# One-column activations that place ScalarE's table loads in an encoder layer

## The edit

Four activations of one column are added. They read `eps` and write a column of `spare` that nothing reads: a root at the head of each `post_norm`, ahead of its waits; a sigmoid behind the root in the second `post_norm`; and a silu behind the root of the norm before the feed-forward part. Each stands ahead of the first activation of its table set, so that the compiler's load stands there too.

```diff
+        spare = sb(top, "spare", [P, 4])
...
             def post_norm(n, name, last, gain):
                 done = bank_done(name, last)
+                nc.scalar.activation(spare[:, n:n + 1], eps[:], ACT.Sqrt)
                 if n:
                     act.wait_ge(S["m_summed"], 5)
                 for b in range(4):
...
                     if b == 0:
                         token_root(2 * n + 1, 6 if n == 0 else 4)
+                        if n:
+                            nc.scalar.activation(spare[:, 2:3], eps[:], ACT.Sigmoid)
...
             token_root(2, 7)
+            nc.scalar.activation(spare[:, 3:4], eps[:], ACT.Silu)
             round_chunk(AT[("up", 2)])
             act.wait_ge(S["m_spread"], 2)
             copy(rffn[:], ps[:, 7, 0:TOK]).then_inc(S["rffn_ready"], 1)
```

## What the kernel has to compute

```python
def rms_norm(x, g):
    xf = x.astype(jnp.float32)
    y = xf * lax.rsqrt(jnp.mean(xf * xf, axis=-1, keepdims=True) + EPS)
    return (y * g.astype(jnp.float32)).astype(x.dtype)

    # encoder_layer
    h = rms_norm(x, ln_mix_pre)
    z = h @ w_in
    ...                                   # pooling and softmax attention
    mix = jnp.concatenate([pool_out, attn_out], axis=-1) @ w_out
    x = x + rms_norm(mix, ln_mix_post)
    h = rms_norm(x, ln_ffn_pre)
    f = (jax.nn.silu(h @ w_gate) * (h @ w_up)) @ w_down
    x = x + rms_norm(f, ln_ffn_post)
    e = p @ w_ple_proj
    g = jax.nn.sigmoid((x @ w_ple_gate + b_ple_gate).astype(jnp.float32)).astype(x.dtype)
    return x + e * g
```

## Where the time went without the edit

| | |
|---|---|
| time, median of 2 runs | 403.69 us (401.43 and 405.96) |
| profiled execution, its own time | 400.83 us |
| its span on the slowest core | 399.3 us (all cores 395.2 to 399.3) |
| busy share: TensorE, VectorE, ScalarE, GpSimd | 92%, 62%, 53%, 52% |
| chain that ended last | PE 64%, DVE 10%, DMA 9%, ACT 7%, issue 6% |
| the root's table loads, both in that chain | 1.28 us at 164.69 us, 1.28 us at 367.20 us |
| longest TensorE entry of that chain | 176.69 us, from 184.16 to 360.9 us |

### One profiled run, no edit

One profiled execution on the slowest core, in us unless ns is written; L12 is line 12 of the kernel. 1 busy time (PEld: TensorE's weight loads), 2 busy tenths in 40 slices (PEclk: granted clock), 3 DMA queues, 4 the chain that ended last, 5 costly groups with the idle time before them and its releaser, 6 DMA issues.

```text
span 399.3 us, 7850 instructions; the slowest of 8 cores (395.2 to 399.3 us)
## 1 busy us (share of the span) xinstructions
PE 366.3 (92%) x2760; PEld 350.6 (88%) x2760; DVE 247.9 (62%) x300; ACT 211.2 (53%) x319; POOL 208.4 (52%) x130
## 2 busy tenths in 40 slices
PE   7887996698999997698999999999999999997996
PEld 7787885577787997698999999999999999996995
DVE  2565688388887116593856665666665666565846
ACT  3766372498996028364455445444344444447561
POOL 0438864643688205204868755655655655448090
PEclk9899999899999999598999999999999999999899
DMA  6489624600000398402565566546566556664002
GB/s 189 143 266 292 193 71 103 211 28 0 3 0 2 110 278 268 136 2 94 170 231 191 194 222 206 170 162 202 177 201 194 176 163 200 198 185 154 2 2 105
DMA packets 18646, 58.87 MB, mean 147 GB/s; under 512 B 2224, under 2 KB 4912, under 8 KB 18480
## 3 DMA queue, kind: packets, MB, share of 16 engines
q1 hardware_dynamic: 18032, 57.95, 45.9%
q10 hardware_dynamic: 576, 0.42, 0.4%
HBM read 56.26 MB, written 1.05 MB: 144 GB/s over the span
## 4 chain that ended last, share of the span: by engine, by line
PE 64%; DVE 10%; DMA 9%; ACT 7%; issue 6%; POOL 2%; SPq 1%; DVEq 0%; ACTq 0%; POOLq 0%
PE ps L329 62%; DMA xr<-in_xt 5%; DVE sqsum L1133 3%; DMA raw<-in_weights 3%; PE ps L335 3%; ACT prob L819 1%; ACT whi L707 1%; DVE negmax L1081 1%; POOL rope L1241 1%; ACT L711 1%; ACT h L707 1%; POOL wlo L1230 1%; DVE k_a L1020 1%; ACT pt L707 1%; DVE q_a L1050 1%
## 5 line engine op out<-in xcount | busy, mean ns | idle before, releaser
L1230 POOL TENSOR_TENSOR wlo<-raw,whi 128x1024 fp32r<-128x1024 f32 x65 | 162.1, 2502 | 128.2 <-ACT whi L707 128.1
L329 PE MATMUL ps<-xg,whi 128*128 128x256 f32 x832 | 151.0, 282 | 0.0
L329 PEld LDWEIGHTS ps<-xg,whi 128*128 128x128 f32 x832 | 129.1, 190 | 0.0
L707 ACT ACTIVATE whi<-raw 128x1024 fp32r<-128x1024 f32 (+1 forms) x100 | 99.1, 1002 | 46.9 <-PE ps L329 33.3
L329 PE MATMUL ps<-xg,wlo 128*128 128x256 f32 x416 | 113.1, 282 | 0.0
L957 DVE TENSOR_TENSOR wlo<-raw,whi 128x1024 fp32r<-128x1024 f32 x27 | 52.3, 1942 | 43.1 <-ACT whi L707 43.0
L329 PEld LDWEIGHTS ps<-xg,wlo 128*128 128x128 f32 x416 | 77.7, 190 | 0.0
L329 PE MATMUL ps<-ff_hl,whi 128*128 128x256 f32 x352 | 65.9, 281 | 0.0
L329 PEld LDWEIGHTS ps<-ff_hl,whi 128*128 128x128 f32 x352 | 55.5, 189 | 0.0
L329 PE MATMUL ps<-ff_hl,wlo 128*128 128x256 f32 x176 | 49.4, 281 | 0.0
L1199 DVE TENSOR_TENSOR ff<-sil,gu 128x256 f32<-128x256 f32 x22 | 39.1, 1779 | 15.0 <-ACT sil L908 15.0
(11 more groups left out here) (136 smaller groups left out, 515.6 us busy)
## 6 DMA issues: line engine op xcount, KB each, us to landing
raw<-in_weights SPq DMA_DIRECT2D x92, 512.0 KB, 4.4
xr<-in_xt SPq DMA_DIRECT2D x7, 512.0 KB, 5.5
keys<-keys SPq DMA_DIRECT2D x4, 256.0 KB, 4.1
x<-in_xown_d SPq DMA_DIRECT2D x1, 1024.0 KB, 6.6
y<-squares SPq DMA_DIRECT2D x8, 128.0 KB, 1.7
raw<-in_kv_weights SPq DMA_DIRECT2D x5, 128.0 KB, 3.4
counts<-in_counts_d SPq DMA_DIRECT2D x1, 512.0 KB, 4.0
raw<-in_kv_weights ACTq DMA_DIRECT2D x3, 128.0 KB, 5.6
```

The costliest lines, as they stand in the source:

```text
L329: return nc.tensor.matmul(out, lhs, rhs, start=start, stop=stop, skip_group_check=True)
L707: copy = lambda out, src, **k: nc.scalar.activation(out, src, ACT.Copy, **k)
L1230: G.tensor_tensor(wlo[:, c % RING], raw[:, c % RING], f(whi[:, c % RING]), ALU.subtract)\
```

## Timing with the edit

Run time went down by 2.0%.

| | before | changed |
|---|---|---|
| time, median of all runs | 403.75 us (401.28 to 426.55, 10 runs) | 397.39 us (393.09 to 425.09, 11 runs) |
| ratio | | 0.9797, 95% interval 0.9738 to 0.9857 |
| span of the slowest core, profiled execution | 399.3 us | 393.5 us |
| spans of all cores, median | 395.9 us | 387.3 us |

The highest runs on both sides are disturbed ones, in which one die ran at a lower clock; every ratio here leaves such runs out, so it is not the quotient of the two medians beside it. The kernel became 2.0% faster, 1.4 to 2.6%.

The account below looks back on a forecast made before the run. TensorE was taken to bound most of the kernel (92% busy). First normalisation -3.2, last normalisation +0.3, silu's load +0.5 and sigmoid's load 0 summed to -2.4 us, so 401.2 us, range 398.4 to 404.4.

Parts of the forecast that it names:

- The first normalisation: First normalisation: root's table load leaves the chain (1.28 us) and VectorE's second addition shortens (about 1.9 us); gain 3.2 us.
- the gap: First normalisation: GpSimd idles from 159.5 us on, so VectorE's second addition ends near 160.6 us instead of 162.5.
- The last normalisation: Last normalisation: 1.28 us leaves the chain, squares come 1.5 us later; 0.6 us earlier or 1.6 later, counted +0.3.
- The bad case: Last normalisation: the second addition is held by GpSimd's third subtraction, so the stage ends 1.6 us later.
- Silu's load: Start of the feed-forward part: load moves ahead of the third up chunk's rounding, GpSimd's rest ends later; +0.5 us.
- The sigmoid's load: Tail: load goes from where TensorE bounds the tail into slack; 0 us.
- The load itself: Both normalisations: the root's table load takes 1.28 us on the chain of waits and leaves it.

## Looking back

### Why the prediction missed

**The outcome has two main causes of about equal size.** The change adds four one-column activations, which pull table loads ahead, and a tensor of 128x4 for their output. The changed kernel takes 0.980 of the time before. With the new tensor alone and no activation, the kernel took 0.9904 (0.9857 to 0.9951); with the four activations and no tensor moved (called the loads alone below), 0.9897 (0.9853 to 0.9941). The product is 0.980. The prediction was 401.2 us, 2.4 us less than before, and 397.39 was measured. It had no term for the tensor, which is the step that put the time outside its range, and it forecast the loads at 2.4 us, where they measured 4.2 us (1.03% of 403.75, interval 2.4 to 5.9).

**The missing term: the new tensor moves the operands of most matmuls.** The prediction read the 128x4 tensor as mere room for the dummies' output. It moves `xg`, `ff_hl`, `h`, `keys` and `mix` by 32 bytes. In the feed-forward part, where TensorE is never idle and its granted clock is 1.00, a matmul of 128x256 then takes 117.6 or 113.1 ns instead of 118.5 or 117.1, so that part takes 169.8 or 163.4 us instead of 171.1 or 169.2, counted from its first product with `w_down` to the last. The kernel with only the unused tensor shows the new values (169.8 and 163.5), the kernel with only the loads moved doesn't (171.0, 169.1 and once 173.0), and a kernel in which only the feed-forward part's tensors moved by 32 bytes has 169.8 and 163.5 there and the old 119.5 to 120.4 ns in its first stage. That shows the place of this stretch's tensors as the cause. Which tensor counts is not shown, as TensorE's operands moved together with what other engines use; nor is what in the address matters: with a move of 64 bytes all cores had a third pace, 118.1 ns. Nor is it known what picks one of two paces on a core of the same program; the pace is held through the whole part. Since the time is that of the slowest core, a core's faster pace counts only where that core would have been the latest: between the two profiled executions the median core gained 8.6 us, the slowest 5.8.

**The first normalisation: the mechanism was right, the gap included.** The prediction put the load's 1.28 us and another 1.9 us from VectorE's second addition of squares, which should find GpSimd idle, 3.2 us in all. With the loads alone the root came 3.3 us earlier (8.38 to 5.12 us behind the mixing product, medians of eight cores), and the addition went from about 2.65 us to 0.69 on every core. That the size fits so well is in part luck: with the same activation at the same place the root came 2.6 us earlier in the changed kernel (5.81) and 2.1 us earlier with that activation alone (6.29), and the cores of one kernel lie up to 3.9 us apart. With the load left in place and 1.56 us of copies ahead of the squares instead, the root still came 1.9 us earlier. Delaying ScalarE helped, because it delayed GpSimd's next subtraction, and VectorE's addition waits out one that is running. The eight traces have 448 such additions. The 189 that began while GpSimd was not subtracting took 0.68 or 0.69 us; of the 259 that began during a subtraction, 255 ended 0.54 to 0.65 us after it, and the other four, which began in its last 0.04 us, waited out the next one too (up to 2.93 us). The Trainium skill, page "SBUF — State Buffer", section Terms, describes a port pair that VectorE and GpSimd share by an exclusive lock held for a full instruction, so that "the loser **fully blocks**". By that rule, the trace agrees: the addition takes 0.69 us when GpSimd is idle and 2.64 us beside a subtraction of about 2.5 us.

**The last normalisation: mis-sized.** The prediction weighed a gain of 0.6 us, should the second addition find the gap, against a loss of 1.6 and counted 0.3 us of loss. With the loads alone the last root took 5.07 us instead of 5.93 and what follows it to the next product 3.56 instead of 3.92, together a gain of 1.2 us (medians); in the changed kernel they took 4.81 and 2.88, a gain of 2.2. The bad case came on none of these sixteen cores: the first addition, 1.43 us instead of 0.69, waited out GpSimd's second subtraction, and the second one always found the gap (0.69 us instead of 2.67). By these stretches, 1.5 us of what the prediction missed of the loads lie here.

**The clock: a second missing term.** TensorE's granted clock is at one of two levels, 1.00 (2.4 GHz) or 0.50 (1.2 GHz), and it fell to the lower one around both normalisations, where TensorE waits for sums and roots. Between 150 and 190 us its mean was 0.83 to 0.91 on the eight cores before, 0.96 to 1.00 with the loads alone and 0.87 to 1.00 in the changed kernel. From the first root to the first product of gate 0, cores without a drop there took 3.14 or 3.15 us in all eight traces, and the others 3.66 to 4.24. With the loads alone that stretch and the next, to the second root, shrank by 0.2 and 0.3 us (medians), which the prediction had at nothing. In the last normalisation every core had a stretch at 0.50 before, and none had in the changed kernel. The windows view of 345 to 375 us, core 1, before and then changed:

```profile
345.00:375.00 30.00, 27.42 (x208) 0.89 0.34 110
```

```profile
345.00:375.00 30.00, 28.04 (x237) 1.00 0.40 126
```

With the loads alone five cores of eight still had the drop, and with the tensor alone all eight. So the loads decide part of it; what the tensor adds is open.

**Silu's load: right.** Pulled ahead of the rounding of the third up chunk, it was forecast to cost 0.5 us, because the low part of the third up chunk comes later than TensorE wants it. The stretch from the root to the first product with `w_down` grew from 7.43 to 8.01 us, and with only the first root's load moved it stayed at 7.43.

**The sigmoid's load: not tested alone.** It was forecast at nothing. It stands right behind the last root and took 1.28 us there. The end, from the first product of the sigmoid's gate to TensorE's last, shrank from 22.95 to 22.01 us in the changed kernel, but neither with the loads alone (22.95) nor with the tensor alone (22.88). Its cause is open.

**The load itself.** Its 1.28 us were taken from the rows and hold in every run. The Trainium skill, page "ScalarE: Activation LUTs", section What ACT_TABLE_LOAD costs, states about 1283 ns for the load and about 1380 ns of drain with it. The trace agrees on the first; a drain beside it doesn't show as idle time here: in the changed kernel the load at 157.27 us begins 0.03 us after the rounding of a chunk before it ends (at 157.24), and the activation behind it begins at 158.56, 0.01 us after the load.

### What to carry to other kernels

A new tensor, however small and unused, is a change of its own: list what it moves, and time the tensor alone beside the change before giving the gain to the instructions. Where TensorE is busy without a break, count the matmuls in a fixed window on every core; a pace that differs at the same granted clock was worth 1.3 to 7.7 us here over the feed-forward part, and the slowest core decides. When a load or any work moves ahead on one engine, follow what it delays on the engines behind it: here a delay of ScalarE opened a gap for VectorE between two subtractions of GpSimd, which brought the root 1.9 us earlier, more than the 1.28 us of the load itself.

### What was not expected of the hardware

- The pace of back-to-back 128x256 matmuls at a granted clock of 1.00 depends on where the tensors of the stretch stand: 118.5 or 117.1 ns at the old addresses (and 119.8 ns, 1252 matmuls in 150 us, on one core with only the loads moved), 117.6 or 113.1 ns with 32 bytes added, 118.1 ns with 64. Cores of one program differ in which of the values they have, by up to 6.3 us over the feed-forward part (169.8 against 163.5).
- VectorE's addition of 128x512 took 2.67 us instead of 0.69 beside a GpSimd subtraction, and 1.56 us of work added to ScalarE brought the first root 1.9 us earlier (8.38 to 6.51 us behind the mixing product). The whole kernel's ratio with that work was 0.9964, and its interval reaches 1.0003.
